# Threshold bit steps spread over the projection units, and the top-k selection split and moved in a two-block model on one Trainium2 core

**Profiler page.** One profiled execution on the slowest core, in us unless ns is written; L12 is line 12 of the kernel. 1 busy time (PEld: TensorE's weight loads), 2 busy tenths in 40 slices (PEclk: granted clock), 3 DMA queues, 4 the chain that ended last, 5 costly groups with the idle time before them and its releaser, 6 DMA issues.

```text
span 2204.2 us, 25891 instructions
## 1 busy us (share of the span) xinstructions
PE 2114.9 (96%) x9834; PEld 1698.6 (77%) x9834; DVE 1100.8 (50%) x1720; ACT 747.2 (34%) x1189; POOL 178.0 (8%) x159
## 2 busy tenths in 40 slices
PE   5999999999999999999987898999999999999998
PEld 4888888878888887688855667878788888888877
DVE  7743463663334373867778884473321222222236
ACT  3311124431112443655765654232111112111133
POOL 1000002300000231112200000310000000000000
PEclk6999999999999999999979999999999999999999
DMA  8433333222111422201100002221111111111131
GB/s 299 146 117 95 101 105 94 78 66 68 47 42 52 127 80 86 59 11 39 54 23 1 1 1 103 89 77 48 48 57 45 43 55 48 41 55 54 49 127 77
DMA packets 222092, 154.75 MB, mean 70 GB/s; under 512 B 6565, under 2 KB 209462, under 8 KB 221878
## 3 DMA queue, kind: packets, MB, share of 16 engines
q1 hardware_dynamic: 215392, 134.53, 20.1%
q0 software_dynamic: 4608, 16.78, 2.3%
q10 hardware_dynamic: 2006, 2.31, 0.3%
HBM read 145.21 MB, written 8.39 MB: 70 GB/s over the span
## 4 chain that ended last, share of the span: by engine, by line
PE 85%; DVE 9%; ACT 4%; issue 2%; POOL 1%; ACTq 0%; DMA 0%; DVEq 0%; POOLq 0%; SPq 0%
PE pair L2068 36%; PE pair L2085 18%; PE pair L2518 8%; PE pair L2304 5%; PE pair L2271 3%; PE pair L2126 3%; PE pair L2405 2%; PE pair L2373 2%; PE pair L2588 1%; DVE act_region L1686 1%; PE pair L2387 1%; PE pair L2097 1%; PE pair L2292 1%; ACT proj L983 1%; DVE w_lo L1310 1%
## 5 line engine op out<-in xcount | busy, mean ns | idle before, releaser
L1316 DVE TENSOR_TENSOR w_lo<-w_raw,w_hi 128x1024 fp32r<-128x1024 f32 x101 | 123.8, 1225 | 672.4 <-ACT w_hi L767 672.2
L767 ACT ACTIVATE w_hi<-w_raw 128x1024 fp32r<-128x1024 f32 x102 | 108.2, 1061 | 804.0 <-PE pair L2068 623.1
L2068 PE MATMUL pair<-act_hi,w_hi 128*128 128x512 f32 x1168 | 361.3, 390 | 1.8 <-ACT v_all L923 1.8
L2068 PE MATMUL pair<-act_lo,w_hi 128*128 128x512 f32 x1168 | 359.7, 389 | 0.0
L2068 PE MATMUL pair<-act_hi,w_lo 128*128 128x512 f32 x1168 | 359.5, 389 | 0.0
L2068 PEld LDWEIGHTS pair<-act_hi,w_hi 128*128 128x128 f32 x1168 | 218.9, 188 | 48.8 <-ACT v_all L923 2.2
L2068 PEld LDWEIGHTS pair<-act_lo,w_hi 128*128 128x128 f32 x1168 | 219.2, 188 | 45.7
L2068 PEld LDWEIGHTS pair<-act_hi,w_lo 128*128 128x128 f32 x1168 | 219.2, 188 | 45.6
L2085 PE MATMUL pair<-act_hi,w_hi 128*128 128x512 f32 x608 | 245.8, 404 | 3.7 <-DVE act_lo L1329 2.0
L2085 PE MATMUL pair<-act_hi,w_lo 128*128 128x512 f32 x608 | 239.4, 394 | 0.0
L2085 PE MATMUL pair<-act_lo,w_hi 128*128 128x512 f32 x608 | 239.4, 394 | 0.0
(11 more groups left out here) (406 smaller groups left out, 3166.2 us busy)
## 6 DMA issues: line engine op xcount, KB each, us to landing
w_raw<-w_in SPq DMA_DIRECT2D x76, 512.0 KB, 3.7
w_raw<-w_out SPq DMA_DIRECT2D x48, 512.0 KB, 3.9
w_raw<-w_gu SPq DMA_DIRECT2D x48, 512.0 KB, 3.7
w_raw<-w_down SPq DMA_DIRECT2D x24, 384.0 KB, 3.0
act_region<-w_ada SPq DMA_DIRECT2D x16, 512.0 KB, 13.4
sq<-w_ada POOLq DMA_DIRECT2D x16, 512.0 KB, 4.1
sq_sum<-w_ada POOLq DMA_DIRECT2D x16, 512.0 KB, 4.8
yT<-x SPq DMA_DIRECT2D x8, 512.0 KB, 7.6
```

What stands on the lines that cost most here:

```text
L767: A(w_hi[s_][:], w_raw[s_][:], ACT.Copy).then_inc(hi_ready, 1)
L1316: v.tensor_tensor(w_lo[s_][:], w_raw[s_][:], f32(w_hi[s_][:]), ALU.subtract)\
L2068: i = mm(bank[pair][:, h * HALF:(h + 1) * HALF], w[slot][:, k, :], a[:, k, h * HALF:(h + 1) * HALF], start=(k == 0 and w is w_hi and a is ...
```

**Old kernel.**

| what | value |
|---|---|
| median of 3 runs | 2200.95 us (2200.82 to 2204.13) |
| the profiled execution | 2206.01 us, span 2204.2 us |
| TensorE busy | 2114.9 us, 96% of the span |
| VectorE busy | 1100.8 us, 50% |
| ScalarE busy | 747.2 us, 34% |
| chain that ended last | TensorE 85%, VectorE 9%, ScalarE 4%, issue 2% |

**Reference program.**

```python
def block(args):                                   # dsa_attention, block i of 8
    qblk, qiblk, wiblk, i = args
    ...
    idx_logits = jnp.einsum('bthd,bsd->bths', qiblk, ki)
    score = jnp.einsum('bth,bths->bts', wiblk * idx_scale, jax.nn.relu(idx_logits))
    score = jnp.where(allowed[None], score, -jnp.inf)
    _, sel = lax.top_k(score, topk)                # topk = 256 of up to 1024 keys
    ...
    logits = jnp.einsum('bthd,btkhd->bhtk', qblk, k_sel) * scale
    logits = logits - slopes[None, :, None, None] * dist[:, None]
    p = jax.nn.softmax(logits, axis=-1)
    return jnp.einsum('bhtk,btkhd->bthd', p, v_sel)
```

**Patch.** The bit steps have a table of their own: ten instead of eight run in the value chunks, and two or three in each of the units 2 to 10, so that none is left for units 11 and 12; the mixer's pieces on VectorE are tied to the same units as before. The masks of tiles 2 and 3 are made ahead of attention, and those of tiles 4 to 7 in blocks 0 to 3, in six parts, one in each item. A mask takes two wide operations fewer: the comparison with the count is fused with the product by the equality map, which is now kept in a buffer (`same`), and the scaling by the mask value moves into `one_id`. The signal `bits_done` is given after the settling instead of ahead of it.

```diff
--- before.py
+++ after.py
@@ -68,8 +68,10 @@
 BITS = 31
 SIGN_TILES = (3, 5, 6)
 COUNT_TILES = (2, 4, 7)
-BITS_IN_V = TT
-BITS_LAST = 12
+BITS_IN_V = (1, 1, 1, 2, 1, 1, 1, 2)
+BITS_IN_UNIT = {2: 2, 3: 2, 4: 2, 5: 2, 6: 3, 7: 2, 8: 2, 9: 3, 10: 3}
+assert sum(BITS_IN_V) + sum(BITS_IN_UNIT.values()) == BITS
+EARLY_SEL = (SEL0, SEL0 + 1)
 
 
 def column(i):
@@ -99,6 +101,17 @@
 UNIT_SLOT = [S_AU, S_AU + 1] + [S_BQ + n for n in range(8)] + [S_CQ + n for n in range(4)]
 MIX_AFTER = 6
 ROUND_STEPS = 2.4
+
+
+def bits_in_v(t):
+
+    return range(sum(BITS_IN_V[:t]), sum(BITS_IN_V[:t + 1]))
+
+
+def bits_in_unit(n):
+
+    at = sum(BITS_IN_V) + sum(k for n_, k in BITS_IN_UNIT.items() if n_ < n)
+    return range(at, at + BITS_IN_UNIT.get(n, 0))
 
 
 def pieces(n):
@@ -628,7 +641,7 @@
             for i, w in enumerate(WINDOWS):
                 own.did(g.tensor_scalar(win_fix[:, i, :], iota_t[:], float(w), 1.0 / w, ALU.min, ALU.mult))
             own.did(g.iota(bit_no[:], pattern=[[-1, 32]], base=BITS - 1, channel_multiplier=0))
-            own.did(g.tensor_copy(one_id[:], identity[:]))
+            own.did(g.tensor_scalar(one_id[:], identity[:], MASKED, None, ALU.mult))
             for b in range(CH // 2):
                 for m in range(2):
                     own.did(g.memset(q_scale[64 * m:64 * m + 64, b:b + 1], CD ** -0.5 / slope(2 * b + m)))
@@ -994,7 +1007,8 @@
                     act.wait_ge(x_kept, 32)
                 A(av_nat[:, t, :], o[:, 0:A_W], ACT.Gelu_apprx_tanh).then_inc(vc_copied, 1)
                 A(cv_nat[:, t, :], o[:, A_W:HALF], ACT.Copy).then_inc(vc_copied, 1)
-                bit_signs(t)
+                for s_ in bits_in_v(t):
+                    bit_signs(s_)
             act.wait_ge(wsT_done, 1)
             A(wsT, bank[2][:, 0:AG * P].rearrange("p (g t) -> p g t", g=AG), ACT.Copy).then_inc(wsT_copied, 1)
             act.wait_ge(dist_iota, 1)
@@ -1011,9 +1025,7 @@
                     act.wait_ge(mix_ready, MIX_CHUNKS)
                 if n == N_UNITS - 1:
                     act.wait_ge(bits_done, 1)
-                if n == BITS_LAST:
-                    for s_ in range(BITS_IN_V + 2 * (n - 2), BITS):
-                        bit_signs(s_)
+                if n == 12:
                     act.wait_ge(signs_done, len(SIGN_TILES) * BITS)
                 o = bank[1 - n % 2][:]
                 if n < 6:
@@ -1022,9 +1034,8 @@
                     A(proj[:, UNIT_SLOT[n], :], o, ACT.Copy, scale=q_scale[:, n - 10:n - 9]).then_inc(p3_copied, 1)
                 else:
                     A(proj[:, UNIT_SLOT[n], :], o, ACT.Copy).then_inc(p3_copied, 1)
-                if n < BITS_LAST:
-                    for r in range(2):
-                        bit_signs(BITS_IN_V + 2 * (n - 2) + r)
+                for s_ in bits_in_unit(n):
+                    bit_signs(s_)
 
             def exps(item):
 
@@ -1638,15 +1649,15 @@
                 u_ = proj[:, S_AU + b, a * HALF:(a + 1) * HALF]
                 v.tensor_tensor(u_, t_, u_, ALU.mult).then_inc(mix_ready, 1)
 
+            out_at = bits_in_unit(MIX_AFTER + 1)[0]
             for s_ in range(BITS):
                 bit_step(s_)
-                if s_ == 9:
+                if s_ == bits_in_unit(2)[-1]:
                     mixer_norm()
-                if s_ == 11:
+                if s_ == bits_in_unit(3)[-1]:
                     mixer_scale()
-                if 20 <= s_ < 20 + MIX_CHUNKS:
-                    mixer_out(s_ - 20)
-            dve.sem_inc(bits_done, 1)
+                if out_at <= s_ < out_at + MIX_CHUNKS:
+                    mixer_out(s_ - out_at)
             sign_settle()
             own.did(v.tensor_tensor(thr_s[:], f32(thr[:]), sign[:], ALU.mult))
 
@@ -1654,19 +1665,20 @@
 
                 q, n = column(i), keys(i)
                 t1, eq = thr_s[:, q:q + 1], buf_b[:, 0:n]
+                same = junk[:, 0:n] if i in EARLY_SEL else proj[:, S_AU, 0:n]
                 if step == 0:
                     own.did(v.tensor_scalar(tile(i), tile(i), sign[:, q:q + 1], None, ALU.mult))
+                if step == 1:
                     own.did(v.tensor_scalar(eq, tile(i), t1, 0.0, ALU.is_gt, ALU.add, accum_out=cnt[:, q:q + 1]))
                     own.did(v.tensor_scalar(cnt[:, q:q + 1], cnt[:, q:q + 1], -1.0, float(TOPK), ALU.mult, ALU.add))
-                if step == 1:
-                    own.did(v.tensor_scalar(eq, tile(i), t1, None, ALU.is_equal))
-                    own.did(v.tensor_tensor_scan(eq, eq, eq, 0.0, ALU.bypass, ALU.add))
                 if step == 2:
-                    own.did(v.tensor_scalar(eq, eq, cnt[:, q:q + 1], None, ALU.is_le))
-                    own.did(v.scalar_tensor_tensor(eq, tile(i), t1, eq, ALU.is_equal, ALU.mult))
+                    own.did(v.tensor_scalar(same, tile(i), t1, None, ALU.is_equal))
                 if step == 3:
-                    own.did(v.scalar_tensor_tensor(eq, tile(i), t1, eq, ALU.is_gt, ALU.add))
-                    v.tensor_scalar(sel_bias[:, sel_at(i):sel_at(i) + n], eq, -1.0, -MASKED, ALU.add, ALU.mult)\
+                    own.did(v.tensor_tensor_scan(eq, same, same, 0.0, ALU.bypass, ALU.add))
+                if step == 4:
+                    own.did(v.scalar_tensor_tensor(eq, eq, cnt[:, q:q + 1], same, ALU.is_le, ALU.mult))
+                if step == 5:
+                    v.scalar_tensor_tensor(sel_bias[:, sel_at(i):sel_at(i) + n], tile(i), t1, eq, ALU.is_le, ALU.subtract)\
                         .then_inc(sel_done, 1)
                     dve.wait_ge(sel_done, i - SEL0 + 1)
 
@@ -1743,6 +1755,10 @@
                     r4 = ss.unsqueeze(3).broadcast_to([P, TT // 2, BH, BV])
                 v.tensor_tensor(o4, o4, r4, ALU.mult).then_inc(ob_normed, 1)
 
+            dve.sem_inc(bits_done, 1)
+            for i in EARLY_SEL:
+                for step in range(6):
+                    select(i, step)
             dve.wait_ge(dist_ready, 1)
             biased(0)
             for k in range(N_ITEMS):
@@ -1751,8 +1767,8 @@
                     biased(k + 1)
                 if it < BH:
                     combine(k)
-                if it < 4 and SEL0 <= i + 1 < TT:
-                    select(i + 1, it)
+                if SEL0 + len(EARLY_SEL) + i < TT:
+                    select(SEL0 + len(EARLY_SEL) + i, it)
                 if k < MIX_CHUNKS:
                     b, a = divmod(k, 2)
                     dve.wait_ge(s_hi, SP_MIX + k + 1)
```

**Forecast.** It took TensorE as the limit over the whole span, waiting for VectorE where the change acts. Terms -3.5 - 9.5 + 5 = -8 us gave 2193 us, 8 times in 10 between 2185 and 2201.

**Effect.** New time over old: 0.9974, so close to no change.

The changed kernel took 2197.44 us (median of 12 runs, 2189.39 to 2200.28) beside 2201.11 us for the kernel before; the ratio is 0.9974 with a 95% interval of 0.9964 to 0.9983, so it is faster by 0.26%. The profiled execution took 2189.69 us, span 2187.9 us.

A forecast was written before the change was run, and what follows sets the result against it.

The forecast's parts named there:

- Blocks 4 to 7: Second term, blocks 4 to 6 of attention: their masks leave, TensorE gains about half of its 19.3 us VectorE waits, -9.5 us.
- Blocks 0 to 3: Third term, early attention: block 0 gets a mask at 5 us, blocks 1 to 3 about 1.3 more each; half charged, +5 us.
- the clock at zero: TensorE's granted clock, 0.52 at the start, might rise or stay low in the early blocks; no effect was counted.
- The start: First term, start of attention: early masks fit under units 12 and 13, the 3.3 us copy wait goes, -3.5 us.
- no new stall from the denser bit steps: Part of the first term: denser bit steps cause no new stall, since ScalarE idles between value chunks.
- The rival: Late weights from ScalarE and mask-loaded early blocks idling TensorE into low clock eat the gain, 2206 us; slower had 0.08.

**Why the forecast's direction held, and which steps missed.**

The main cause of the measured gain (2197.44 us against 2201.11, ratio 0.9974; in a second set 2193.82 against 2202.48, ratio 0.9966) is blocks 4 to 7 of attention, which went from 141.6 to 129.1 us: with no mask left to make there, TensorE's waits fell from 15.8 to 7.4 us, and the same matmuls took 4.2 us less, at a granted clock of 1.00 instead of 0.98. The gain is small because blocks 0 to 3, into which the masks of score tiles 4 to 7 were moved, went from 81.3 to 86.6 us. With the start, from the last projection matmul to the first exponential (7.2 to 5.2 us), and the projection units (136.5 to 137.3 us) that makes -8.3 us in the profiled executions. The forecast, -8 us and 2193 us in a range of 2185 to 2201, had the direction and the sum of the stages. That the sum fits so closely is luck in part: blocks 4 to 7 gave 3.0 us more than forecast, the start and the units 2.4 us less. The medians of the two sets moved by 3.7 and 8.7 us, with executions between 2189.4 and 2200.3 us.

**Blocks 4 to 7, forecast -9.5 us, measured -12.5.** The forecast argued that the masks leave these blocks and that TensorE gains only its waits for VectorE. The waits it had about right (-8.35 us in all); the 4.15 us of faster matmuls it had left out with the clock. The stretch that it read as the fifth and sixth blocks, 1240 to 1260 us, lies in the sixth (block 5) alone. And most of the gain did not need the move. With the masks left in blocks 3 to 6, one block ahead of their use, but in six parts, blocks 4 to 7 took 133.9 us; with the same passes in four parts they took 141.3 us. So the even split over six items is worth 7.4 us by itself, and moving the masks out then adds 4.8. (Masks moved out in four parts were not run; without masks in these blocks the split should not matter there, so the move might have won the whole by itself.) The split works through three waits of TensorE ahead of the first masked logits of blocks 4 to 6, 2.94, 2.10 and 2.29 us in four parts and 1.73, 0.69 and 0.68 in six, and through the clock behind them: 4.1 of the 7.4 us are matmuls, at 1.00 instead of 0.96. The waits in four parts are the same, to the hundredth, as in the kernel before with its eight passes. The two passes that were fused away bought little: 141.3 us with six passes in four parts, 141.6 us with eight, and 143.2 in another trace with eight.

**Blocks 0 to 3, forecast +5 us, measured +5.3, by another way.** The forecast charged half of the added VectorE work as waiting, most of it in block 0, and left the clock at zero. Leaving the clock out was the step that failed: TensorE's waits in these blocks came to 13.1 us before and 13.3 after, and the same 376 matmuls took 5.1 us longer, at a clock of 0.78 instead of 0.86. That the two sizes agree is luck. Block 0 grew by 2.2 us, near the half of the 4.0 us of VectorE work that it got, and blocks 2 and 3 shrank by 1.2 and 0.5; block 1 grew by 4.9. There a wait of TensorE of 1.80 us, 1.06 before, was followed by the lower level of the clock: four logits matmuls took 1.65 us instead of 0.92, at a granted clock of 0.50 instead of 1.00, and the block's last items 11.2 us instead of 6.4. The Trainium skill, "TensorE: Matmul & The Clock Gate", section "What's actually happening", says that the clock has two levels and is set by how busy the engine was of late; the traces agree on the two levels, with 1.65 and 0.92 us for the same matmuls. And compared with what could be had, the price was much larger: with the masks in blocks 3 to 6 blocks 0 to 3 took 74.6 us, 12.0 less, and the kernel 2186.24 us, 7.6 less than the changed one in the same set, with the same work on VectorE (155.8 and 155.2 us in attention). With only block 1 kept free of a mask the kernel took 2190.67 us, and block 1 14.2 us instead of 20.9; of these 6.7 us, 5.0 are the same matmuls at a higher clock and 1.7 waits.

**The start, forecast -3.5 us, measured -2.0, and -1.1 with the units.** The forecast had TensorE's whole wait of 3.3 us for the copy of the last unit go; 2.1 of it stayed, as ScalarE first prepares weights for 1.06 us and then copies for 1.00. The forecast also had the early masks, those made ahead of attention, end under the last units. They ended 4.9 us behind the last projection matmul, because two passes of VectorE, a comparison of 0.16 us and a pass of 0.75 us, were held up by subtractions of GpSimd that began just ahead of them, and took 2.23 and 2.82 us. With these subtractions put behind block 5 the two passes took 0.16 and 0.75 us and the start 3.3 us. The Trainium skill, "SBUF — State Buffer", section "Who interferes with whom", says that a VectorE instruction with two inputs in SBUF contends with a GpSimd instruction that reads SBUF; the traces agree with these four numbers. The later subtractions won nothing for the kernel (2196.36 us): they held up another VectorE pass, 2.16 us instead of 0.22, where they then ran, and block 6 grew by 1.4 us. The new table of bit steps did what was forecast of it: without the change of the masks it brought the start to 3.3 us. But "no new stall from the denser bit steps" missed: the units took 0.8 us more, with two waits of 0.7 and 0.5 us for weights where there had been one of 0.7, and alone the bit steps moved the median by 2.1 us only (ratio 0.9989).

**The rival** in the forecast, late weights and a lower clock in the early blocks up to 2206 us, named the real counterweight: some 0.5 us of late weights and 5.1 us of clock. It was not large enough to turn the sign.

**Open.** The 22 executions of the changed kernel spread over 11 us, the four with the masks in blocks 3 to 6, in six parts, over 2.5. An execution near 2199 us was not caught in a trace. The kernel with later subtractions, at 2196.36 us, had one more fall of the clock, in block 2, which then took 24.1 us instead of 19.7; that the longer executions of the changed kernel have this too is possible, not shown. In the two traced ones, 3.45 us apart, the whole difference lay outside attention. The part behind attention, which no variant changes, took between 850.4 and 856.6 us in the eight traces, one execution each; so a difference of a few us between two medians need not come from attention at all, and the times of the stages are the firmer evidence.

**What to carry to other kernels.**

The same filler work on the second engine took 208.5, 212.3, 215.7 or 216.5 us of attention according to where it was put and in how many parts: put it into stages where the main engine is full, spread evenly over the steps, and read the wait that each part ends in rather than count its passes. In a stage of short matmuls with waits a longer wait can be paid twice, once in time and again in the clock behind it. Work of GpSimd that is not needed yet should not run beside a tight chain of VectorE with two inputs in SBUF; moved, it can hit the next such chain.

**What the runs showed of the hardware.**

The clock fell to its lower level behind waits as short as 1.80 us in block 1 (1.65 against 0.92 us for four matmuls) and 1.55 us in block 2 (2.08 against 1.13 us), where TensorE had worked in short pieces before. The length of the wait alone does not decide. In block 2 the two traces of the changed kernel have waits of 1.42 and 1.28 us at the same place, the kernel with block 1 free of a mask has one of 1.61 us, and in all three the clock stayed at full speed there. In block 5 a wait of 2.10 us was followed by full speed in the kernel before (1.60 us for twelve value matmuls) and by the lower level with the masks in blocks 3 to 6 in four parts (2.93 us).

A comparison of three numbers per row on VectorE can take 2.23 us instead of 0.16, and a pass of one number per row 2.16 us instead of 0.22, when a two-input subtraction runs on GpSimd. Counting passes with one input tensor in SBUF, in the kernel before, ran beside such a subtraction in 1.01 and 1.15 us for 768 and 896 elements per row, in line with 0.75 us for 512 ahead of it.
